# Group norm without its mean, norms on another engine, and loads moved in a retention and Fourier layer

## The edit

- The value columns of w_in are centred on chip, head by head (CEN, on VectorE), so that the output of a head has mean zero, and the norm is by the mean square alone.
- The norm goes piece by piece (4 chunks): ScalarE squares with a sum (GSQ), GpSimd adds EPS and raises to -1/2 (RT), VectorE multiplies (N). Before, VectorE took the statistics of all 16 chunks (BN), then made variance and mean in a chain with a square root on ScalarE (T), and ScalarE scaled and shifted (N). O now uses two PSUM banks and not four, and the two set free go to the ring of the pieces.
- The same power of -1/2 on GpSimd replaces ScalarE's Sqrt and VectorE's reciprocal in the norm of x for b = 0 (RS).
- Rotation and transpose of piece 0 stand one slot earlier; each scan direction has four state buffers, before two.
- Head 0's weights come in three transfers (v; q and k; gate). The copy of x into the output, before one transfer, is eight. w_out comes in eight parts, one per slot of the Fourier round. All 16 shuffles are issued ahead of the loads of x that stood between them.

```diff
-        self.st = [[v32(take(512), 128) for _ in range(2)] for _ in range(2)]
-        self.bn = v32(take(16 * 6 * 4), 96).rearrange("p (c s) -> p c s", c=16)
-        self.rvar, self.rtA, self.rtB, self.rrs, self.mean, self.nb = [self.small(16) for _ in range(6)]
+        self.st = [[v32(take(512), 128) for _ in range(4)] for _ in range(2)]
+        self.gj = v16(take(1024), 512).rearrange("p (c e) -> p c e", c=4)
+        self.gsq, self.gve, self.grs = [v32(take(64), 16) for _ in range(3)]
...
-            q.wait_ge(("winr0", 0))
+            q.wait_ge(("wing",))
...
-    q.wait_ge(("rgate", 0, 1, 0))
-    dma(out=M.out[0], in_=M.x[0]).then_inc(s.up("xcopy", by=16), 16)
+    def copy(i, *after):
+        q.wait_ge(after)
+        rows = slice(i * L // 8, (i + 1) * L // 8)
+        dma(out=M.out[0, rows, :], in_=M.x[0, rows, :]).then_inc(s.up("xcopy", i, by=16), 16)
+    for i in range(5):
+        copy(i, "proj", 0, 1, 3 * i + 1)
+    for i in range(5, 8):
+        copy(i, "proj", 0, 3, 4 * i - 16)
...
-    for r in range(12):
+    for r in range(16):
         shuffle(0, r)
     for t in range(3):
         load_xb(t)
-    for r in range(12, 16):
-        shuffle(0, r)
     load_GG(0)
...
-    for r in range(12):
+    for r in range(16):
         shuffle(1, r)
+    load_GG(1)
     for t in range(4, 7):
         load_xr(t)
-    for r in range(12, 16):
-        shuffle(1, r)
-    load_GG(1)
...
-    load_head(0, 0)
+    dma(out=M.WINR[0][:, :, 256:384], in_=win_v[:, :, 1280:1408]).then_inc(s.up("winv", by=16), 16)
+    dma(out=M.WINR[0][:, :, 0:256], in_=win_v[:, :, 1024:1280]).then_inc(s.up("winqk", by=16), 16)
+    dma(out=M.WINR[0][:, :, 384:512], in_=win_v[:, :, 1408:1536]).then_inc(s.up("wing", by=16), 16)
...
-    q.wait_ge(("xn0", 11))
-    load_head(0, 1)
-    q.wait_ge(("xn0", 19))
-    dma(out=M.WADG, in_=wada_v[:, :, 2048:3072]).then_inc(s.up("wadg", by=16), 16)
-    load_head(0, 2)
+    e.memset(M.mhalf, -0.5).then_inc(s.up("mhalf"), 1)
+    q.wait_ge(("mhalf",))
...
-        if (h, sd, p) == (3, 1, 3):
-            q.wait_ge(("rgate", b, 3, 3))
-            dma(out=M.WOUT, in_=M.wout_d.rearrange("(k p) c -> p k c", p=128)).then_inc(s.up("wout", b, by=16), 16)
...
+        def RS(k):
+            q.wait_ge(("ssq0", 2 * k + 1))
+            if k >= 2:
+                q.wait_ge(("rs0", k - 2))
+            e.tensor_scalar(out=M.ve[k % 2], in0=M.ssq[k % 2], scalar1=EPS, scalar2=None, op0=ALU.add).then_inc(
+                s.up("ve0", k), 1)
+            q.wait_ge(("ve0", k))
+            if k >= 2:
+                q.wait_ge(("xn0", 2 * k - 3))
+            e.tensor_tensor(out=M.rs[k % 2], in0=M.ve[k % 2], in1=M.mhalf[:, 0:2], op=ALU.pow).then_inc(
+                s.up("rs0", k), 1)
+            if k == 7:
+                load_head(0, 1)
+        def CP(h):
+            if h == 0:
+                q.wait_ge(("xn0", 19))
+                dma(out=M.WADG, in_=wada_v[:, :, 2048:3072]).then_inc(s.up("wadg", by=16), 16)
+                load_head(0, 2)
+        def RT(h, p):
+            part = slice(4 * p, 4 * p + 4)
+            q.wait_ge(("gsq", b, h, p))
+            e.tensor_scalar(out=M.gve[:, part], in0=M.gsq[:, part], scalar1=EPS, scalar2=None, op0=ALU.add).then_inc(
+                s.up("gve", b, h, p), 1)
+            q.wait_ge(("gve", b, h, p))
+            e.tensor_tensor(out=M.grs[:, part], in0=M.gve[:, part], in1=M.mhalf, op=ALU.pow).then_inc(
+                s.up("grs", b, h, p), 1)
         def ST(h, sd, p):
             if sd == 0 and p == 0:
                 start(h)
             for c, to in scan_steps(sd, p):
                 q.wait_ge(("state%d" % sd, b, h, c))
-                e.tensor_copy(out=M.S[:, sd, to, :], in_=M.st[sd][c % 2]).then_inc(s.up("cast%d" % sd, b, h, to), 1)
+                e.tensor_copy(out=M.S[:, sd, to, :], in_=M.st[sd][c % 4]).then_inc(s.up("cast%d" % sd, b, h, to), 1)
             loads(b, h, sd, p)
-        retention_order(b, ST=ST)
+        def F(r):
+            if 5 <= r < 13:
+                kc = r - 5
+                q.wait_ge(("rgate", b, 3, 3), ("X", b, r - 3))
+                dma(out=M.WOUT[:, kc, :], in_=M.wout_d[kc * 128:(kc + 1) * 128, :]).then_inc(
+                    s.up("wout", b, kc, by=16), 16)
+        retention_order(b, F=F, RS=RS, S0=CP, ST=ST, RT=RT)
...
-            q.wait_ge(bank.take(4 + p, "On", b, h, p))
+            q.wait_ge(bank.take(4 + p % 2, "On", b, h, p))
             for c in range(4 * p + 3, 4 * p - 1, -1):
                 q.wait_ge(("cast0", b, h, c) if c else None, ("cast1", b, h, c) if c < 15 else None)
-                o = ps[4 + p][:, c % 4 * 128:(c % 4 + 1) * 128]
+                o = ps[4 + p % 2][:, c % 4 * 128:(c % 4 + 1) * 128]
...
-EARLY = {6: [("R", 0)], 8: [("X", 0)], 9: [("R", 1)], 10: [("QD", 0), ("KV", 0, 0)], 11: [("X", 1), ("ST", 0, 0)],
+EARLY = {5: [("R", 0)], 7: [("X", 0)], 9: [("R", 1)], 10: [("QD", 0), ("KV", 0, 0)], 11: [("X", 1)], 12: [("ST", 0, 0)],
          13: [("R", 2), ("QD", 1), ("KV", 0, 1)], 15: [("X", 2), ("ST", 0, 1)], 16: [("R", 3), ("QD", 2), ("SC", 0)],
          17: [("X", 3), ("PT", 0), ("KV", 0, 2)], 18: [("SC", 1), ("ST", 0, 2)], 19: [("PT", 1)]}
 LATE = {0: [("QD", 3), ("KV", 1, 3), ("SC", 2)], 1: [("ST", 1, 3), ("KV", 0, 3), ("PT", 2)],
-        2: [("KV", 1, 2), ("ST", 0, 3)], 3: [("ST", 1, 2), ("SC", 3)],
-        4: [("KV", 1, 1), ("PT", 3), ("O", 3)], 5: [("ST", 1, 1), ("BN", 3), ("KV", 1, 0), ("O", 2)],
-        6: [("ST", 1, 0), ("BN", 2)], 7: [("O", 1)], 8: [("BN", 1), ("O", 0)], 9: [("BN", 0)], 10: [("T",)], 11: [("N", 3)],
-        12: [("N", 2)], 13: [("N", 1), ("OTp", 3)], 14: [("N", 0), ("OT", 3), ("OTp", 2)], 15: [("OT", 2), ("OTp", 1)],
-        16: [("OT", 1), ("OTp", 0)], 17: [("OT", 0)]}
+        2: [("KV", 1, 2), ("ST", 0, 3)], 3: [("ST", 1, 2), ("SC", 3), ("KV", 1, 1)],
+        4: [("PT", 3), ("ST", 1, 1), ("O", 3)], 5: [("GSQ", 3), ("KV", 1, 0), ("O", 2)],
+        6: [("RT", 3), ("GSQ", 2), ("ST", 1, 0)], 7: [("N", 3), ("RT", 2)],
+        8: [("O", 1), ("N", 2), ("OTp", 3)], 9: [("GSQ", 1), ("O", 0), ("OT", 3), ("OTp", 2)],
+        10: [("RT", 1), ("GSQ", 0), ("OT", 2)], 11: [("N", 1), ("RT", 0)], 12: [("N", 0), ("OTp", 1)],
+        13: [("OT", 1), ("OTp", 0)], 14: [("OT", 0)]}
...
+CENTRES = {(0, 0, 16): 1, (0, 1, 14): 2, (0, 2, 14): 3, (1, 0, 15): 2, (1, 1, 15): 3}
...
+        ring = (2, 3, 6, 7) if wide[0] else (2, 3)
+        banks[key] = ring[next(used) % len(ring)]
...
-        def RS(k):
-            q.wait_ge(("ssq0", 2 * k + 1), ("eps",), ("rs0", k - 2) if k >= 2 else None)
-            act(M.sd[k % 2], M.ssq[k % 2], ACTF.Sqrt, bias=M.eps).then_inc(s.up("sd0", k), 1)
...
-        def T(h):
-            q.wait_ge(("var", b, h))
-            act(M.rtA[0], M.rvar[0], ACTF.Sqrt).then_inc(s.up("gsd", b, h), 1)
-        def N(h, p):
-            q.wait_ge(("nb", b, h))
-            for c in range(4 * p, 4 * p + 4):
-                ins = act(M.O[:, c, :], ps[4 + p][:, c % 4 * 128:(c % 4 + 1) * 128], ACTF.Identity,
-                          scale=M.rrs[0][:, c:c + 1], bias=M.nb[0][:, c:c + 1])
-            ins.then_inc(s.up("On", b, h, p), 1)
+        def GSQ(h, p):
+            q.wait_ge(("out", b, h, 4 * p))
+            if h or p < 3 or b:
+                q.wait_ge(("gsq", b, h, p + 1) if p < 3 else ("gsq", b - (h == 0), h - 1 if h else 3, 0))
+            for c in range(4):
+                ins = act(M.gj[:, c, :], ps[4 + p % 2][:, c * 128:(c + 1) * 128], ACTF.Square, scale=128.0 ** -0.5,
+                          accum_out=M.gsq[:, 4 * p + c:4 * p + c + 1])
+            ins.then_inc(s.up("gsq", b, h, p), 1)
...
-        def RS(k):
-            q.wait_ge(("sd0", k))
-            e.reciprocal(out=M.rs[k % 2], in_=M.sd[k % 2]).then_inc(s.up("rs0", k), 1)
+        def CEN(h):
+            q.wait_ge(("winr%d" % h, b) if b or h else ("winv",))
+            wv = M.WINR[h][:, :, 256:384]
+            chain(e.tensor_reduce(out=M.wm, in_=wv, op=ALU.add, axis=mybir.AxisListType.X))
+            chain(ts(M.wm, M.wm, -1.0 / 128, None, ALU.mult))
+            tt(wv, wv, M.wm.unsqueeze(2).to_broadcast([128, 8, 128]), ALU.add).then_inc(s.up("cen", b, h), 1)
...
-                    was = M.st[sd][1 - c % 2]
+                    was = M.st[sd][(c + 1 if sd else c - 1) % 4]
                     q.wait_ge(("state%d" % sd, b, h, c + (1 if sd else -1)))
-                if 2 <= (15 - c if sd else c):
-                    q.wait_ge(("cast%d" % sd, b, h, to + (2 if sd else -2)))
+                if 4 <= (15 - c if sd else c):
+                    q.wait_ge(("cast%d" % sd, b, h, to + (4 if sd else -4)))
                 elif h:
                     q.wait_ge(("cast%d" % sd, b, h - 1, 0 if sd else 15))
-                stt(M.st[sd][c % 2], was, M.gC[:, 4 * sd + h:4 * sd + h + 1], ps[k][:, c % 4 * 128:(c % 4 + 1) * 128],
+                stt(M.st[sd][c % 4], was, M.gC[:, 4 * sd + h:4 * sd + h + 1], ps[k][:, c % 4 * 128:(c % 4 + 1) * 128],
...
-        def BN(h, p):
```

(92 more changed lines are left out.)

31 lines of the change are left out of this document (12 added, 19 removed).

## What the kernel has to compute

```python
BATCH, SEQ, D_MODEL, CTX_LEN, EPS = 16, 2048, 1024, 256, 1e-6
N_RET_HEADS, RET_HEAD_DIM, RET_CHUNK = 4, 128, 128

def step(state, qkv):                      # one chunk of 128 tokens, one head, each direction
    scores = einsum('nd,md->nm', qc, kc) * decay_mat
    inner = einsum('nm,me->ne', scores, vc)
    cross = einsum('nd,de->ne', qc * q_decay, state)
    new_state = chunk_decay * state + einsum('md,me->de', kc * k_decay, vc)
    return new_state, inner + cross

def gated_retention(o, r_gate, gn_gain):   # o = forward + backward outputs, per head of 128 channels
    mu = mean(o, axis=-1)
    var = mean(square(o - mu), axis=-1)
    o = (o - mu) * rsqrt(var + EPS)
    return o * gn_gain * silu(r_gate)

h = modulate(rms_norm(x, g_pre), shift, scale)
f_in, f_gate, q, k, v, r_gate = split(h @ w_in)
q, k = axial_rotary(q) * QK_SCALE, axial_rotary(k)
ret = bidirectional_retention(q, k, v, decay_logit, st_fwd, st_bwd)   # states from the context
y = concat([fourier_branch(f_in, f_gate, w_fourier), gated_retention(ret, r_gate, gn_gain)]) @ w_out
x_next = x + gate * rms_norm(y, g_post)
```

## Where the time went without the edit

| | before |
|---|---|
| time, median of 3 runs | 755.4 us (755.36 to 756.83) |
| profiled execution, its time / span of its slowest core | 758.14 us / 755.8 us |
| PE busy / mean granted clock | 611.7 us (81%) / 0.973 |
| ACT busy | 407.3 us (54%), of it 27 ACT_TABLE_LOAD 34.6 us |
| DVE busy | 406.2 us (54%), of it 128 BATCH_NORM_STATS2 28.4 us |
| POOL busy | 108.0 us (14%) |
| chain that ended last | PE 57%, DVE 12%, DMA 10%, ACT 10%, issue 9% |

### Its profile

The page is one execution under the profiler, slowest core; times in us unless marked ns, Lnnn a source line. Parts: engine busy times, 40 slices in busy tenths (PEclk is TensorE's granted clock), DMA queues, the critical chain, the costliest instruction groups (busy, mean ns, idle before and its releaser), DMA issues.

```text
span 755.8 us, 13633 instructions; the slowest of 8 cores (746.8 to 755.8 us)
## 1 busy us (share of the span) xinstructions
PE 611.7 (81%) x4272; PEld 355.5 (47%) x4272; DVE 406.2 (54%) x929; ACT 407.3 (54%) x779; POOL 108.0 (14%) x301
## 2 busy tenths in 40 slices
PE   0328667979799797799888899989989898778994
PEld 0315444655566454445444455645646455443441
DVE  2034655675766752412466655665766652424876
ACT  6038844473662952554777656284572852643332
POOL 4000021222213130000012121212213121000000
PEclk9999979999999999999999999999999998999998
DMA  8999556069993047530199996003000018440784
GB/s 184 178 205 309 89 69 101 1 90 162 168 158 67 2 65 101 130 68 1 58 219 214 180 137 87 2 1 112 1 2 2 1 22 136 116 62 1 235 294 166
DMA packets 30305, 79.35 MB, mean 105 GB/s; under 512 B 2966, under 2 KB 13462, under 8 KB 30108
## 3 DMA queue, kind: packets, MB, share of 16 engines
q1 hardware_dynamic: 14988, 49.62, 26.1%
q0 software_dynamic: 15248, 28.88, 25.3%
HBM read 77.99 MB, written 25.17 MB: 136 GB/s over the span
## 4 chain that ended last, share of the span: by engine, by line
PE 57%; DVE 12%; DMA 10%; ACT 10%; issue 9%; POOL 1%; DVEq 1%; another core or an unknown queue 0%; SPq 0%; ACTq 0%; POOLq 0%
PE ps L629 14%; PE ps L705 11%; ACT R L890 8%; PE ps L637 6%; DMA R<-w_in 6%; PE ps L510 6%; PE ps L612 4%; DVE R L1092 4%; DMA R<-R 4%; DVE R L1084 3%; DVE R L1089 2%; PE ps L566 2%; PE ps L657 2%; ACT L890 1%; PE ps L647 1%
## 5 line engine op out<-in xcount | busy, mean ns | idle before, releaser
L890 ACT ACTIVATE R<-ps 128x512 bf16<-128x512 f32 (+6 forms) x366 | 217.2, 626 | 289.2 <-PE ps L629 99.8
L629 PE MATMUL ps<-R 128*128 128x384 bf16 x1024 | 188.8, 333 | 24.0 <-DMA R<-w_in 10.5
L629 PEld LDWEIGHTS ps<-R 128*128 128x128 bf16 x1024 | 97.9, 100 | 87.9 <-issue 33.3
L1084 DVE TENSOR_TENSOR R<-R 128x1024 bf16<-128x1024 bf16 (+4 forms) x212 | 111.9, 567 | 23.3 <-ACT R L890 12.4
L1092 DVE SCALAR_TENSOR_TENSOR R<-R,ps 128x128 f32<-128x128 f32 x240 | 83.3, 347 | 76.6 <-PE ps L657 45.1
L705 PE MATMUL ps<-R 128*128 128x512 bf16 x512 | 113.3, 379 | 0.3 <-DVE R L1084 0.3
L475 POOL CAST R<-R 128x128 bf16<-128x128 f32 x240 | 72.5, 303 | 258.3 <-DVE R L1092 258.2
L890 ACT ACTIVATE R<-R 128x512 bf16<-128x512 bf16 (+7 forms) x164 | 96.1, 624 | 6.5 <-DMA R<-x 2.2
L1084 DVE TENSOR_TENSOR R<-ps,R 128x512 bf16<-128x512 f32 (+2 forms) x82 | 50.3, 633 | 57.4 <-PE ps L540 48.2
L705 PEld LDWEIGHTS ps<-R 128*128 128x128 bf16 x512 | 49.4, 98 | 57.6 <-issue 1.3
L890 ACT ACTIVATE R<-ps,R 128x128 bf16<-128x128 f32 (+1 forms) x138 | 56.4, 517 | 24.9 <-DVE R L1092 23.8
(11 more groups left out here) (70 smaller groups left out, 505.7 us busy)
## 6 DMA issues: line engine op xcount, KB each, us to landing
R<-x SPq DMA_DIRECT2D x48, 512.0 KB, 7.1
out<-R POOLq DMA_DIRECT2D x16, 512.0 KB, 9.3
out<-R SPq DMA_DIRECT2D x16, 512.0 KB, 4.1
R<-w_in POOLq DMA_DIRECT2D x6, 1024.0 KB, 18.9
R<-w_ada POOLq DMA_DIRECT2D x8, 512.0 KB, 24.0
R<-w_out POOLq DMA_DIRECT2D x2, 2048.0 KB, 18.6
R<-R SPq DMA_DIRECT2D x64, 64.0 KB
R<-ctx SPq DMA_DIRECT2D x4, 512.0 KB, 14.6
```

The costliest lines, as they stand in the source:

```text
L629: ins = e.matmul(ps[k][:, 0:384], M.hT[:, ic, t * 128:(t + 1) * 128], W(ic, 1024 + h * 512, 1408 + h * 512), start=ic == 0, stop=ic == 7)
L890: return e.activation(out=out, in_=in_, func=func, **kw)
L1084: return e.tensor_tensor(out=out, in0=in0, in1=in1, op=op)
```

## On the chip

Faster: a run takes 5.2% less time than it did.

The changed kernel takes 715.89 us (median of 4 runs, 715.66 to 721.22) against 755.38 us before (4 runs, 753.91 to 756.83): the ratio is 0.948, 95% interval 0.945 to 0.950, so it is faster by 39.5 us. That is inside the predicted range of 712 to 745 us, near its fast end.

A forecast was written before the change was run, and what follows sets the result against it. TensorE was taken to bound b = 1's retention, ScalarE to be busiest in the start's norm, and shuffle waits to hold the Fourier rounds. Gains 16 + 8 + 8 = 32 us, less 4 for GpSimd: 755.4 - 28 = 727 us, range 712 to 745.

The forecast's parts named there:

- Fourier rounds, 16 us expected from the spread loads: Fourier rounds: w_out in eight parts and shuffles ahead of x save 20 us of shuffle waits, counted as 16 for remaining crowding.
- three waits for shuffles: Fourier rounds: chain waits of 10.9, 9.0 and 8.8 us for shuffles between partitions, each expected to fall to about 3 us.
- Heads, 8 us expected at 1 us a head: Retention heads: TensorE wins at most 3.8 us idle per window; 1 us a head counted from wider ring and four states.
- ScalarE's work: Retention: ScalarE gives up scalings (24.7 us in b = 1), takes on squares about as long, and loses eight more table loads.
- Start, 8 us expected from the square roots: Norm at the start: ScalarE loses square roots and some eight table loads at 1.28 us each; about 8 us on the path.
- mostly behind TensorE: Retention: VectorE loses 28.4 us of statistics, gains 32 multiplications and some 12 us of centring, mostly hidden behind TensorE's work.
- 4 us taken back for waits on GpSimd: Whole kernel: 4 us deducted from the gain because GpSimd does its powers in order with casts and issues.
- slow case: Heads lose 4 us each over 8, Fourier waits unchanged, only norm's 8 us won: 779 us; slower by over 0.2%: 0.06.

## Afterwards

### Why the prediction was right, and where its terms were wrong

The main cause of the measured outcome is that TensorE stopped waiting in the retention heads. The six heads behind the first of each batch entry took 283.7 us before and 257.9 after: 25.8 us, against a gain of 39.5 in all (25.8 in the heads and 20.2 in the Fourier rounds, less 5.9 at the start). In head 2 of the second batch entry TensorE was busy 42.4 of 46.8 us before, and 41.0 of 41.2 after. Two parts of the change do it together: the norm by pieces with a mean square, and the two PSUM banks that it frees for the other pieces. With the banks alone taken back the kernel took 741.1 us, against 715.9, and the heads 16.5 us more; with the old norm as well, 766.8 us and 14.9 us more in the heads, more than the 757.3 of the kernel before beside it. What in the norm does it (fewer table loads, shorter blocks on ScalarE, no statistics on VectorE, earlier places of the pieces) was not separated. The second cause is the spread loads: with the old loads put back alone the kernel took 735.8 us, and the two Fourier rounds 15.9 us longer. The old norm and ring, with the new loads kept, cost the rounds the same 15.9 us, so their 20.2 us need the norm as much as the loads.

- **Direction and range: right.** Forecast 727 us with 712 to 745, measured 715.9. The sum was 28 us off, the measured gain 39.5. That the total is so near is in part luck: the heads gave 17.8 us more than counted and the rounds 4.2 more, no 4 us were lost to GpSimd, and the start was off by 13.9 the other way.
- **Fourier rounds, 16 us expected from the spread loads: right that they count, incomplete, and sized by the wrong measure.** The rounds got shorter by 20.2 us. Putting w_out back as one load, and the loads of x back between the shuffles, gave 15.9 us of it back; the norm and ring, for which the prediction counted nothing here, gave back as much. The step to the number was unsound: it took three waits for shuffles out of the chain, 28.7 us, and expected them to shrink to about 3 us each. After the change such waits in the chain add up to 58.1 us. A wait in the chain that ended last is not what TensorE waits: in the round of the second entry TensorE itself waited, in the changed kernel with the old loads, 4.5 us for stores that shuffles hold and 4.6 us for the last shuffles, and 2.9 us for the last shuffles with the new loads; in the kernel before it waited 3.6 and 1.8 us for these, and 3.7 us for VectorE at the transposes of the normed output.
- **Heads, 8 us expected at 1 us a head: the term that was mis-sized.** The prediction had the bound in its hand (3.8 us of idle TensorE in a window of 30 us, which is 5.9 for a head of 46.8) and counted a sixth of it, for the wider ring and the four states alone. It gave no reason for so small a share, and it put the new norm, which it told as work shifted between helper engines, at nothing in the heads. In head 2 of the second entry the change took 5.6 of 46.8 us; TensorE's idle time there fell from 4.4 to 0.2 us, though no single wait had been over 1.2 us. With the old norm back on the two-bank ring the waits stood in the trace again, 1.7 us for ScalarE to empty projection banks and 1.0 us for its scaled keys, and the heads took 2.5 us more each. It is a reading of the trace, and not shown by a run of its own, that ScalarE's block of square root, two table loads and 16 scalings in the middle of a head causes them.
- **ScalarE's work: a little less than expected.** The squares were put about as long as the scalings. With the reads of their sums they hold ScalarE for 18.4 us in the second batch entry against 24.7. Of table loads the prediction took away some eight at the start and eight more; 21 of 27 went, five of them at the start and sixteen with the norm of the heads.
- **Start, 8 us expected from the square roots: wrong sign, 5.9 us slower.** ScalarE lost its table loads there, but with square root and reciprocal put back alone (beside the old rotation, which acts later), head 1 of the first batch entry began at 130.6 us, against 131.2 with GpSimd's power and 125.3 before: no difference beyond the scatter of the cores. The power took the place of the square root in the same wait, as VectorE waited 10.9 us for ScalarE's square roots in that stretch before, and 11.0 us for GpSimd's powers after. What costs is, by the trace, the centring, which the prediction put "mostly behind TensorE". The evictions of x that head 0 needs stand behind the first centring, and head 0 begins 1.5 us later. The context's projection for head 1 waits 2.80 us for the second one, and then runs at the lower clock, 5.03 us for 32 matmuls where it took 3.49 before. VectorE and TensorE of the changed kernel there:

```profile
114.69 1.21 DVE L1184 TENSOR_REDUCE R<-R 128x8 f32<-128x1024 bf16 x1
116.01 0.17 DVE L1138 TENSOR_SCALAR R<-R 128x8 f32<-128x8 f32 x1
116.28 1.23 DVE L1134 TENSOR_TENSOR R<-R 128x1024 bf16<-128x1024 bf16 x1
```

```profile
117.66 5.03 PE L591 MATMUL ps<-R 128*128 128x256 bf16 x32 [2.80 <-DVE R L1134]
```

  No kernel was run with the centring moved, so this split is read from one trace and not shown by a run. One transfer for head 0's weights instead of three (beside two scan states, which act later) did not help either: head 0 began 3.2 us later and head 1 at 132.5 us, 1.3 later, so a late start of head 0 reaches head 1 only in part. The cause of the 5.9 us stays open.
- **4 us taken back for waits on GpSimd: none in head 2 of the second entry of the changed kernel.** The chain exists all the same. With two scan states and the old rotations together, TensorE waited 2.17 us in that head for a bank of O, behind a power of 1.04 us on GpSimd, a cast, a scan step and a rotation, and the six heads took 17.5 us more, 2.9 each. That is the chain of squares, GpSimd, multiplication and two banks on which the prediction built its slow case, at 4 us a head. With the two states and not the old rotation they took 1.4 us more, with the old rotation and four states 2.6. The four states and the early rotation are thus each other's spare: the changed kernel would lose almost nothing without one of them, and much without both.

The prediction priced a table load at 1.28 us and nothing beside it. The Trainium skill, in "ScalarE: Activation LUTs", section "What ACT_TABLE_LOAD costs", gives 1283 ns for a load and about 1380 ns of drain beside it for each change of set. The load agrees with this trace to the nanosecond; the drain does not show. In the kernel before, a square root ends at 64.44 us, the load runs 1.28 us, and the next activation starts at 65.75, so a change of set costs about 1.3 us here and the measurement decides:

```profile
64.14 0.30 ACT L890 ACTIVATE R<-R 128x2 f32<-128x2 f32 x1
64.45 1.28 ACT L890 ACT_TABLE_LOAD   x1
65.75 0.98 ACT L890 ACTIVATE R<-ps 128x512 bf16<-128x512 f32 x2
```

### What to carry to other kernels

- Where TensorE is the bound of a stage, its idle time in that stage is about the size of the prize, even when it is scattered over waits of one microsecond on several engines: here a norm in one block (statistics, one square root, then all scalings) stood behind them, and cutting it in pieces also freed the buffers that waited for its end. Count the whole idle time as possible, and give a reason for each part that you leave out.
- Size a transfer's cost by what the bounding engine waits for, not by its length in the chain that ended last: here the shuffles in that chain grew from 28.7 to 58.1 us while their rounds got 20.2 us shorter.
- Undo parts one at a time and in pairs. Two parts here cost 1.4 and 2.6 us alone and 17.5 together, and a verdict from single removals would have called both useless.

### What the runs showed of the hardware

- A power on GpSimd: 128x4 elements take 1.04 us, where an add of a constant on the same 128x4 takes 0.23 us and a cast of 128x128 0.31 us. In the kernel with two states and the old rotation two casts stood behind it, and VectorE waited 2.27 us for the first.
- A ScalarE square of 128x128 with a sum takes 285 ns and the read of its accumulator 218 ns, and a scaling and shift of the same shape with two per-row operands took 505 ns before. Taken one by one the two forms cost the same; in a row they do not, as the instructions overlap: 64 squares with their reads hold ScalarE for 18.4 us, 64 scalings for 24.7.
- A stall of TensorE can be followed by the lower of its two clock levels. In the round of b = 1 of the kernel before it stands still for 3.63 us, and the next projection, 8 matmuls, takes 3.62 us, against 1.90 for the one ahead of the stall; the granted clock of that round's projections was 0.93. The 2.17 us wait in the head of the kernel with two states and the old rotation was not followed by it: the granted clock of that head was 1.00. Up to the last matmul the granted clock was at 1.2 GHz for 29.0 us before and for 17.6 after (means of the six cores).
